# Tiles times the gain vector, and the running sum of squares around the MLP, held in PSUM; three more weight casts made early for the convolution's output product

**Profile.** How to read it: one execution, slowest core, us unless ns; L and a number is a source line. 1 busy time by engine, 2 the same in 40 slices (tenths; PEclk the granted TensorE clock), 3 DMA queues, 4 the chain that set the end, 5 groups by cost and what they waited for, 6 DMA issues and landing times.

```text
span 2818.9 us, 40877 instructions
## 1 busy us (share of the span) xinstructions
PE 2222.1 (79%) x12632; PEld 1959.1 (69%) x12632; DVE 2015.0 (71%) x3006; ACT 1246.6 (44%) x2130; POOL 2048.5 (73%) x1148
## 2 busy tenths in 40 slices
PE   7997999999999999999998811003334499999997
PEld 7996888888888888899987710002323378887785
DVE  4998652724426258465448999999998889888887
ACT  5435355454454544233531000008987754444443
POOL 4775878989889887587763566787686657777774
PEclk9999999999999999999999965555555599999998
DMA  7552555555555555364446999999899869999996
GB/s 224 166 162 77 192 164 179 192 180 194 192 188 187 186 186 181 111 210 150 162 154 241 411 380 370 385 418 377 349 413 378 343 235 341 323 321 316 317 321 253
DMA packets 232081, 713.84 MB, mean 253 GB/s; under 512 B 17420, under 2 KB 53828, under 8 KB 198848
## 3 DMA queue, kind: packets, MB, share of 16 engines
q1 hardware_dynamic: 168512, 364.08, 38.1%
q0 software_dynamic: 57344, 343.97, 31.2%
q10 hardware_dynamic: 6144, 4.81, 0.6%
HBM read 709.12 MB, written 3.67 MB: 253 GB/s over the span
## 4 chain that ended last, share of the span: by engine, by line
PE 35%; POOL 22%; DVE 19%; issue 18%; DMA 2%; ACT 1%; POOLq 1%; DVEq 1%; ACTq 0%; another core or an unknown queue 0%
PE bank L539 15%; PE bank L541 8%; POOL vrows L503 8%; POOL w_lo L423 5%; DVE rows_split L1991 5%; DVE rows_act L1991 3%; PE bank L544 3%; PE bank L545 3%; PE bank L546 3%; POOL rows_split L486 2%; DVE misc L1676 2%; POOL vring L497 2%; DVE rows_raw L1991 1%; PE bank L870 1%; POOL rows_split L458 1%
## 5 line engine op out<-in xcount | busy, mean ns | idle before, releaser
L423 POOL TENSOR_TENSOR w_lo<-raw,w_hi 128x1024 fp32r<-128x1024 f32 x464 | 1133.3, 2463 | 309.9 <-ACT w_hi L1043 309.2
L1043 ACT CAST w_hi<-raw 128x1024 fp32r<-128x1024 f32 x464 | 483.5, 1050 | 644.0 <-PE bank L541 409.9
L539 PE MATMUL bank<-B,w_hi 128*128 128x512 f32 x1280 | 452.0, 396 | 19.9 <-POOL w_lo L423 8.7
L539 PE MATMUL bank<-A,w_hi 128*128 128x512 f32 x1280 | 446.3, 393 | 3.7 <-DVE X L1705 2.1
L503 POOL DMA_INDIRECT vrows<-in_peer_v,vring x256 | 336.2, 1313 | 146.7 <-POOL vring L497 99.3
L541 PE MATMUL bank<-B,w_lo 128*128 128x256 f32 x1280 | 360.7, 282 | 0.0
L541 PE MATMUL bank<-A,w_lo 128*128 128x256 f32 x1280 | 357.9, 280 | 0.0
L544 PE MATMUL bank<-A,w_hi 128*128 128x256 f32 x1152 | 332.8, 289 | 12.0 <-DVE proj L1758 5.7
L1714 DVE TENSOR_TENSOR sq<-bank,T 128x256 f32<-128x256 f32 x128 | 53.5, 424 | 396.3 <-ACT T L1212 396.3
L545 PE MATMUL bank<-A,w_hi 128*128 128x256 f32 x1152 | 328.8, 285 | 0.0
L546 PE MATMUL bank<-A,w_lo 128*128 128x256 f32 x1152 | 328.7, 285 | 0.0
(11 more groups left out here) (315 smaller groups left out, 4874.8 us busy)
## 6 DMA issues: line engine op xcount, KB each, us to landing
raw<-in_mlp_w SPq DMA_DIRECT2D x128, 1024.0 KB, 5.2
v_raw<-in_peer_v SPq DMA_DIRECT2D x128, 736.0 KB
raw<-in_w_in SPq DMA_DIRECT2D x40, 1024.0 KB, 5.0
raw<-in_cc_w_in SPq DMA_DIRECT2D x64, 512.0 KB, 4.7
raw<-in_cc_w_out SPq DMA_DIRECT2D x16, 1024.0 KB, 5.0
raw<-in_w_out SPq DMA_DIRECT2D x16, 1024.0 KB, 5.1
raw<-in_peer_wq SPq DMA_DIRECT2D x16, 1024.0 KB, 19.1
vrows<-in_peer_v,vring POOLq DMA_INDIRECT x256
```

The source lines that it names most:

```text
L423: nc.gpsimd.tensor_tensor(w_lo[:, s % 4], raw[:, s // 2, 2 * (s % 2):2 * (s % 2) + 2, :], w_hi[:, s % 4].bitcast(F32), ALU.subtract).then_ ...
L539: nc.tensor.matmul(bank[m][:].rearrange("p (s t) -> p s t", s=2), wh, both[:, :, kt, :], start=(kt == 0), stop=False)
L1043: nc.scalar.copy(w_hi[:, s % 4], raw[:, s // 2, 2 * (s % 2):2 * (s % 2) + 2, :]).then_inc(hi_done, 1)
```

**Old kernel.**

| what | value |
|---|---|
| three runs, us | 2827.48, 2821.9, 2834.83 |
| the profiled execution, us | 2820.8 |
| its span, us | 2818.9 |
| TensorE busy, us (share) | 2222.1 (79%) |
| VectorE busy | 2015.0 (71%) |
| GpSimd busy | 2048.5 (73%) |
| granted TensorE clock, mean | 0.883 |
| the output product's four groups, about | 265.6 to 395 us |
| ScalarE's cast of part 3 and of part 4, start, second group | 296.90 and 299.67 us |
| the same, third group | 319.08 and 324.63 us |
| the same, fourth group | 344.05 and 350.87 us |
| the same, first group of the MLP | 370.37 and 376.03 us |

**Reference program.**

```python
def rmsnorm(x, g):
    y = xf * lax.rsqrt(jnp.mean(xf * xf, axis=-1, keepdims=True) + RMS_EPS)
    return (y * g.astype(jnp.float32)).astype(x.dtype)

# conformer_conv, its end
    u = jax.nn.silu(layernorm(u, ln_g, ln_b))
    return u @ w_out + b_out
...
        x = x + y                                                        # y: conformer_conv
        x = x + sq_relu_mlp(rmsnorm(x, norm2_g[i]), mlp_w1[i], mlp_w2[i]) # square(relu(h @ w1)) @ w2
    return rmsnorm(x, final_g)
```

**Patch.** The product of tile and gain goes to the upper halves of the four PSUM banks `misc`, and the running sum to the lower half of `misc[3]`; only its last value is written to `tile_sum` in SBUF. VectorE makes the four low parts of a group first and the four additions after them. In the output product's first group (`G` 8), part 3 of the weights is cast after the last sigmoids, and parts 4 and 5 ahead of the last chunk of Silu; before, these three came after all of Silu.

```diff
+        gained = [misc[m][:, TOK:2 * TOK] for m in range(4)]
...
-                    nc.scalar.copy(A_hi[:, k, :], T[:, k, :]).then_inc(n_hi[n], 1)
+                    nc.scalar.copy(A_hi[:, k, :], gained[m]).then_inc(n_hi[n], 1)
...
             sigmoids(7)
+            round_sub(8, 3, landed(8))
...
             for c, (first, end) in enumerate(CHUNKS):
+                if c == len(CHUNKS) - 1:
+                    for s in range(4, 6):
+                        round_sub(8, s, landed(8))
                 act.wait_ge(n_out["lnc"], c + 1)
...
-                ahead(G, landed(G), landed(G + 1), first=MORE if g else 3)
+                ahead(G, landed(G), landed(G + 1), first=MORE if g else 6)
                 four_more(G + 1)
                 rms_tiles("rms2", g, 0)
...
                 for m in range(4):
                     k = 4 * g + m
-                    V.tensor_scalar(T[:, k, :], X[:, k, :], VT[:, gain + k:gain + k + 1], None, ALU.mult
+                    V.tensor_scalar(gained[m], X[:, k, :], VT[:, gain + k:gain + k + 1], None, ALU.mult
                                     ).then_inc(n_out[n], 1)
+                running = misc[3][:, 0:TOK]
                 for m in range(4):
                     k = 4 * g + m
                     dve.wait_ge(n_hi[n], k + 1)
-                    V.tensor_tensor(A_lo[:, k, :], T[:, k, :], A_hi[:, k, :].bitcast(F32), ALU.subtract
+                    V.tensor_tensor(A_lo[:, k, :], gained[m], A_hi[:, k, :].bitcast(F32), ALU.subtract
                                     ).then_inc(n_op[n], 1)
+                for m in range(4):
+                    k = 4 * g + m
                     dve.wait_ge(n_sq[n], k + 1)
                     if k == 0:
-                        V.tensor_copy(tile_sum[:], xsq[:, m, :]).then_inc(ssq_ok, 1)
+                        V.tensor_copy(running, xsq[:, m, :]).then_inc(ssq_ok, 1)
                     else:
                         dve.wait_ge(ssq_ok, base + k)
-                        V.tensor_tensor(tile_sum[:], tile_sum[:], xsq[:, m, :], ALU.add).then_inc(ssq_ok, 1)
+                        V.tensor_tensor(tile_sum[:] if k == KT - 1 else running, xsq[:, m, :], running, ALU.add
+                                        ).then_inc(ssq_ok, 1)
+                dve.wait_ge(n_op[n], 4 * g + 4)
```

**Estimate beforehand.** TensorE was taken to bound the stretch, so only its waits could be won: 11.3 us at boundaries and MLP's start plus 6.6 in the first group, 17.9 off 2827.5, gives 2809.6, said as 2810 us, range 2800 to 2822.

**After the run.** The edit hardly moved the run time (-0.41%).

| | before | after |
|---|---|---|
| median of 20 runs, us | 2826.34 | 2813.62 |
| lowest, highest | 2810.61, 2839.45 | 2800.72, 2821.78 |
| ratio, 95% interval | | 0.9959, 0.9944 to 0.9973 |
| span of the profiled execution | 2818.9 | 2819.5 |

The kernel became faster by 0.41%, which is 11.6 us of 2826 (7.6 to 15.8 by the interval); the two medians lie 12.7 us apart. The two profiled spans are the same nevertheless, so the traces have to be compared by stages.

A forecast was written before the change was run, and what follows sets the result against it.

The forecast's parts named there:

- the first mechanism that was forecast: Output product's group boundaries: with one operand in PSUM, VectorE's subtractions and additions take about 0.42 us, freeing banks in time.
- The boundary term: Output product's group boundaries and MLP's start: TensorE's waits for the addition to `X` and for `A_lo` go, 11.3 us together.
- the 9.7 us: Three group boundaries: part 3 to part 4 falls from 5.55, 6.82 and 5.66 us to 2.77, gaining 9.7 us.
- The middle boundary's 4.05 us: Second of the three group boundaries: part 3 to part 4 takes 6.82 us against 2.77, a gain of 4.05 us.
- The row behind it: Profile row of VectorE's addition to `X`: 0.41 us with one operand in PSUM, against 2.62 with two in SBUF.
- The early casts' term in the first group: First group: the 4.0 us wait for `w_lo` and 2.6 us of low clock go, gain about 6.6 us.
- nothing would be won at the MLP's end: MLP's end: the same instructions already take 0.42 us and nobody waits for them, so no gain was counted.
- everything later would move along: Later stages: they depend on the chain through TensorE and shift along, less perhaps 1 or 2 us of new collisions.
- The way to a slower kernel: PSUM operands don't escape GpSimd, late `B_lo` lowers TensorE's clock, gathers absorb the rest: near 2832 us; chance of slower 0.03.
- The last Silu chunk: First group: the chunk comes 2 us later, but is needed only by part 6, near 284 us.

**Why the prediction was right in direction and too large.**

**The main cause** of the gain (2826.34 to 2813.62 us in the median of 20 runs, ratio 0.9959, which is 11.6 us) is the first mechanism that was forecast: with one operand in PSUM, VectorE's low parts and additions no longer stand behind GpSimd's `w_lo`. They take 0.42 to 0.43 us instead of up to 2.63, VectorE frees the banks in time, and TensorE's waits of 6.3 us at three group boundaries and of 1.6 us for `A_lo` vanish. With the PSUM tiles and the new order, but the casts late, the kernel took 0.9968 of before, 9.0 us less (4.5 to 13.6), and its stretch from the first addition to `X` to the MLP's first fold fell from 100.49 to 89.06 us. With only the new order, in SBUF, the 6.3 us of waits stayed. The three early casts alone gave 0.9983, or 4.8 us (1.7 to 7.9). The two together are 13.8 us, which agrees with 11.6 within the intervals (7.6 to 15.8 for the whole).

The size was missed. The forecast gain of 17.9 us lies outside that interval, and 0.66 of the chance stood on a gain of over 0.5%, 0.31 on the one within 0.5% that came. The runs prove only the sum too large, as 11.3 and 6.6 us, its two terms, lie within the intervals of the two halves; what was off in each is read from the traces.

**The boundary term, 11.3 us** (9.7 us at three group boundaries and the wait for `A_lo`), **was right for the execution it was read from, and too large as the gain of every execution.** Where TensorE works at 2.77 us a part, as in that execution, the PSUM tiles were worth 11.4 us there. But TensorE also works at 2.83 us a part in some stretches, in both kernels. Then GpSimd pauses longer between two `w_lo` (0.41 us where it was 0.15), an SBUF addition slips in at 0.41 us, and even with all tiles in SBUF little of the boundary loss is left: with the casts alone the first part of a group took 3.04, 3.19 and 3.17 us for a part of 2.83, 0.9 us in all. At that pace the SBUF tiles cost 2.3 us over the stretch: 93.03 us with the casts alone against 90.75 with the whole change. One execution of the kernel before shows both sides: behind the boundary reached at 2.77 us a part the first part took 5.67 us, behind the one reached at 2.83 it took 3.16. And lengthening TensorE's parts, by a superfluous product in each, removed the waits on `X` and left the time about the same (0.998, 0.9953 to 1.0006). So the 9.7 us stand for a range from 0.9 to 9.7, by the pace. The middle boundary's 4.05 us in it also held a stretch of low clock (0.74 from 345 to 350 us). How the 20 runs divide between the paces was not measured, so that this is what brings the mean of the runs below the forecast is argued and not shown.

**The row behind it showed less than was read from it.** That an operand in PSUM escapes GpSimd was read from an addition to `X` of 0.41 us at 320.03. It started in a pause of GpSimd (319.83 to 320.20), where work in SBUF takes 0.41 us too; it is the next two that show it, as they ran inside GpSimd's next `w_lo` (320.20 to 322.58). VectorE and GpSimd in the kernel before:

```profile
320.88 0.42 DVE L1704 TENSOR_TENSOR X<-bank,X 128x256 f32<-128x256 f32 x1
...
321.73 0.41 DVE L1704 TENSOR_TENSOR X<-bank,X 128x256 f32<-128x256 f32 x1
```

```profile
320.20 2.38 POOL L423 TENSOR_TENSOR w_lo<-raw,w_hi 128x1024 fp32r<-128x1024 f32 x1 [0.38 <-ACT w_hi L1043]
```

The forecast also left out that the product of tile and gain, with a single SBUF input and its output in SBUF, stands behind GpSimd: in the kernel before one of the first four took 2.49 us and the four 5.13, where the four with PSUM outputs took 1.65 in each group of the kernel after. That cost nothing, as VectorE then waited 3.07 us for ScalarE.

**The early casts' term in the first group, 6.6 us, was too large in the traces.** The wait of 4.0 us for `w_lo` went as said, and the clock stayed at 1.00 where it had been 0.50. But from the convolution's end to the first addition to `X` the changed kernel won 4.1 and 5.6 us in two executions, and the casts alone 5.2. I had counted no delay ahead of the first Silu, and there is one: from the convolution's end it came after 8.55 us (256.38 to 264.93) instead of 7.06 (255.78 to 262.84), 1.5 us later. ScalarE waited 0.92 us for the bank ahead of part 3's cast and then spent 1.04 us on it, all in front of the squares of the norm. GpSimd's sums and one `w_lo` more ran on until 260.8 us, and VectorE's first centring met it and took 1.24 us instead of 0.69. The rest, 0.9 us, is TensorE's: it did the last sums of the norm at its low clock (the window 256 to 260 us shows 0.60). That part may not be the change's, for in its other execution the kernel before had 0.64 in that window and its first Silu after 7.95 us. TensorE also worked nine pairs of products of the first two parts at 0.64 us instead of five, 1.3 us more. Together with the later Silu that leaves 3.8 of the 6.6 us, against 4.1 measured. The Trainium skill says in "TensorE: Matmul & The Clock Gate", section "What's actually happening", that there are just two such states. The trace agrees in the distance of the pairs of products, 0.64 us and 0.35 us. The kernel with the PSUM tiles but the casts late also had this stretch 2.8 us shorter than the profile before, for the clock stayed at 1.00 after TensorE's wait for `w_lo`, 2.8 us there; so two or three microseconds here are the clock's, whichever kernel runs.

**That nothing would be won at the MLP's end** was right: the instructions there took 0.42 us already. **That everything later would move along** was right: from the MLP's last fold to the end, eight executions of six programs lie between 1724.1 and 1728.3 us, so the gathers absorbed nothing beyond that spread.

**The way to a slower kernel**, PSUM operands that don't escape GpSimd and a last `B_lo` late enough to drop TensorE's clock, was not what happened. The last Silu chunk came 4.3 us later (277.42 us instead of 273.14), where 2 had been forecast, and `B_lo` behind it met a `w_lo` and took 1.35 and 2.14 us in the two executions instead of 1.23; but TensorE did not wait for it, and its clock stayed at 1.00.

I had not seen the pace, which moves single executions by as much as the change: two profiled executions had equal spans (2818.9 and 2819.5 us) while the change's own stretches were 13.9 us shorter, for the MLP took 697.47 us in one and 709.18 in the other.

**What to carry to other kernels.**

Where VectorE shares a stretch with GpSimd, look at the longest durations of its two-input instructions and not at the medians, and ask what they delay: 0.42 us in the median and 2.6 at worst had put 6.3 us of waits on TensorE. Operands moved to a free PSUM bank (here together with another order) removed this at both paces of TensorE, while the other order in SBUF only moved the stalls. A stall that depends on whether GpSimd pauses for 0.15 or 0.41 us can differ between executions, so a gain read from one trace may be far from the mean; and when two spans agree against the runs, compare them stage by stage before believing either.

**What was not expected of the hardware.**

TensorE has two paces at the same granted clock of 1.00: the same pair of products, of 512 and of 256 columns, repeats every 0.347 or 0.353 us, parts take 2.77 or 2.83 us, and the MLP took 697.5 to 711.8 us (in five of the eight executions this holds a short stretch of granted clock 0.50 near the MLP's end). Both paces stand in the traces of both kernels. I saw the pace change near a wait of TensorE: in the kernel before at its 1.6 us wait for `A_lo` ahead of the MLP and again around a wait of 0.6 us between 462 and 473 us, in its second execution at the boundary wait near 348 us, with the order alone at the one near 373 us, and in the changed kernel's second execution around a wait of 0.4 us between 446 and 461 us. Not every wait changes it: with the PSUM tiles and late casts it stayed at 2.77 through waits of 0.6 and 1.6 us. The first profiled execution of the changed kernel, which has no boundary waits, kept 2.83 through the output product and the MLP. What chooses the pace stays open.

Second, a VectorE instruction that waits for GpSimd is shown as busy. VectorE's busy time fell from 2015.0 to 1976.1 us with the same number of instructions, and the low part's wait nowhere appeared as idle time with a releaser.
